# Modulation pieces moved between the passes of three feed-forwards

### What does this kernel compute?

```python
mod_x = (silu(c) @ w_mod[l] + b_mod[l]).reshape(bsz, 9, 1, d)       # w_mod[l]: 1024 x 9216
mod_c = (silu(c_ctx) @ w_mod[l] + b_mod[l]).reshape(1, 9, 1, d)
def sandwich_in(h, m, sub, p):
    return rms_norm(h, p['norm_pre'][sub]) * (1 + m[:, 3*sub+1]) + m[:, 3*sub]
def swiglu(h, wg, wu, wd):                                          # d_ff = 2752
    return (silu(h @ wg) * (h @ wu)) @ wd
def ffn_sub(h, m, sub, j, p):
    y = swiglu(sandwich_in(h, m, sub, p), p['w_gate'][j], p['w_up'][j], p['w_down'][j])
    return h + 0.5 * m[:, 3*sub+2] * rms_norm(y, p['norm_post'][sub])
```

### Which lines change?

The four feed-forwards are (0, 0), (0, 1), (1, 0) and (1, 1), as (layer, which of its two). The table of the first stays. In (0, 1) and (1, 0), which share one table, the 8 pieces of group 0's UP pass go to its DOWN pass (from 8 to 12 pieces, now from step 1 on) and to the last step of the DOWN passes of groups 1 and 2 (2 each). In (1, 1) the 8 pieces of group 0's UP pass go to its DOWN pass. Each feed-forward makes as many pieces as before (72, 72, 16), in the same order.

```diff
@@ -395,10 +395,9 @@
     (0, 0): {(0, UP): [2, 2, 2, 2, 0, 0], (0, DOWN): [0, 2, 2, 2, 2, 2, 2, 2], (1, UP): [2, 4, 2, 2, 2, 4, 2, 4, 2, 2],
              (1, DOWN): [2, 2, 0, 2, 2, 2, 2, 2], (2, UP): [2, 2, 2, 2, 2], (2, DOWN): [2, 2, 2, 2, 2, 2, 2, 0],
              (3, UP): [2, 2, 2, 2, 2, 0, 0]},
-    (0, 1): {(0, UP): [2, 2, 2, 2, 0, 0], (0, DOWN): [0, 0, 0, 2, 2, 2, 2, 0], (1, UP): [2, 2, 2, 2, 2],
-             (1, DOWN): [2, 2, 2, 2, 2, 2, 2, 0], (2, UP): [2, 2, 2, 2, 2], (2, DOWN): [2, 2, 2, 2, 2, 2, 2, 0],
-             (3, UP): [2, 2, 2, 2, 0, 0, 0]},
-    (1, 1): {(0, UP): [2, 2, 2, 2, 0, 0], (1, UP): [2, 2, 2, 2, 0, 0, 0, 0, 0, 0]},
+    (0, 1): {(0, DOWN): [0, 2, 2, 2, 2, 2, 2, 0], (1, UP): [2, 2, 2, 2, 2], (1, DOWN): [2, 2, 2, 2, 2, 2, 2, 2],
+             (2, UP): [2, 2, 2, 2, 2], (2, DOWN): [2, 2, 2, 2, 2, 2, 2, 2], (3, UP): [2, 2, 2, 2, 0, 0, 0]},
+    (1, 1): {(0, DOWN): [0, 0, 2, 2, 2, 2, 0, 0], (1, UP): [2, 2, 2, 2, 0, 0, 0, 0, 0, 0]},
 }
 MOD_AT[1, 0] = MOD_AT[0, 1]
```

### What does the profiler show before the change?

One profiled execution on the slowest core, in us unless ns is written; L12 is line 12 of the kernel. 1 busy time (PEld: TensorE's weight loads), 2 busy tenths in 40 slices (PEclk: granted clock), 3 DMA queues, 4 the chain that ended last, 5 costly groups with the idle time before them and its releaser, 6 DMA issues.

```text
span 2919.8 us, 44695 instructions
## 1 busy us (share of the span) xinstructions
PE 2775.6 (95%) x17096; PEld 2649.4 (91%) x17096; DVE 2024.1 (69%) x3481; ACT 1095.6 (38%) x1888; POOL 805.3 (28%) x619
## 2 busy tenths in 40 slices
PE   6999999999999889999999899999999998899998
PEld 5999999988878889999999899999978877899997
DVE  4877889657345768989886789889656447664334
ACT  3312324453443452324245233324444534522233
POOL 2700313240043275312225821313240123400002
PEclk8999999999999999999999999999999999999999
DMA  6454443442211342443434433443542412453333
GB/s 231 136 154 134 128 130 94 144 149 56 89 55 33 109 152 76 128 137 91 136 100 144 134 113 102 131 129 87 152 133 58 127 36 81 133 144 89 93 93 111
DMA packets 468063, 332.24 MB, mean 114 GB/s; under 512 B 36118, under 2 KB 419452, under 8 KB 467340
## 3 DMA queue, kind: packets, MB, share of 16 engines
q1 hardware_dynamic: 459280, 304.65, 35.8%
q10 hardware_dynamic: 8572, 24.74, 2.3%
HBM read 312.11 MB, written 17.22 MB: 113 GB/s over the span
## 4 chain that ended last, share of the span: by engine, by line
PE 73%; DVE 12%; POOL 4%; ACT 4%; issue 4%; DMA 1%; SPq 0%; POOLq 0%; ACTq 0%; DVEq 0%
PE ps L2282 21%; PE ps L2284 21%; PE ps L2283 21%; POOL scr L842 3%; ACT wsp L1061 2%; DVE wsp L1581 2%; DVE macc L1624 2%; PE ps L2710 2%; PE ps L2685 1%; PE ps L2686 1%; DVE hn L1687 1%; POOL wsp L851 1%; ACT hn L1112 1%; PE ps L2697 1%; PE ps L2344 1%
## 5 line engine op out<-in xcount | busy, mean ns | idle before, releaser
L2282 PE MATMUL ps<-hn,wsp 128*128 128x384 f32 (+1 forms) x2400 | 785.7, 327 | 38.4 <-DVE hn L1687 19.3
L2283 PE MATMUL ps<-hn,wsp 128*128 128x384 f32 (+1 forms) x2400 | 776.3, 323 | 0.0
L2284 PE MATMUL ps<-hn,wsp 128*128 128x384 f32 (+1 forms) x2400 | 775.9, 323 | 0.0
L1581 DVE TENSOR_TENSOR wsp<-raw,wsp 128x1024 fp32r<-128x1024 f32 (+2 forms) x304 | 349.7, 1150 | 325.0 <-ACT wsp L1061 323.4
L2282 PEld LDWEIGHTS ps<-hn,wsp 128*128 128x128 f32 x2400 | 459.9, 192 | 56.8 <-issue 23.3
L1061 ACT ACTIVATE wsp<-raw 128x1024 fp32r<-128x1024 f32 (+2 forms) x344 | 324.9, 945 | 470.8 <-PE ps L2284 255.4
L2283 PEld LDWEIGHTS ps<-hn,wsp 128*128 128x128 f32 x2400 | 461.0, 192 | 0.0
L2284 PEld LDWEIGHTS ps<-hn,wsp 128*128 128x128 f32 x2400 | 460.4, 192 | 0.0
L2282 PE MATMUL ps<-aT,wsp 128*128 128x384 f32 (+1 forms) x1344 | 439.8, 327 | 16.6 <-DVE wsp L1581 5.6
L2284 PE MATMUL ps<-aT,wsp 128*128 128x384 f32 (+1 forms) x1344 | 433.7, 323 | 0.0
L2283 PE MATMUL ps<-aT,wsp 128*128 128x384 f32 (+1 forms) x1344 | 433.7, 323 | 0.0
(11 more groups left out here) (288 smaller groups left out, 4847.2 us busy)
## 6 DMA issues: line engine op xcount, KB each, us to landing
modw<-in_w_mod SPq DMA_DIRECT2D x144, 512.0 KB, 3.8
raw<-in_ffn_w_gate SPq DMA_DIRECT2D x188, 256.0 KB, 3.4
raw<-in_ffn_w_up SPq DMA_DIRECT2D x188, 256.0 KB, 4.1
raw<-in_ffn_w_down SPq DMA_DIRECT2D x96, 256.0 KB, 3.1
raw<-in_ffn_w_down SPq DMA_DIRECT2D x128, 192.0 KB, 2.8
raw<-in_w_in SPq DMA_DIRECT2D x96, 256.0 KB, 3.0
raw<-in_w_out SPq DMA_DIRECT2D x64, 256.0 KB, 3.1
spill<-xT ACTq DMA_DIRECT2D x4, 3072.0 KB, 9.5
```

What stands on the lines that cost most here:

```text
L1581: dve.tensor_tensor(wsp[:, t % 2, 1, 0:width], raw[:, t % RAW, 0:width], wsp[:, t % 2, 0, 0:width].bitcast(F32), ALU.subtract).then_inc(wl ...
L2282: pe.matmul(dst, w(0), x(0), start=first, stop=False)
L2283: pe.matmul(dst, w(0), x(1), start=False, stop=False)
L2284: return pe.matmul(dst, w(1), x(0), start=False, stop=last)
```

### How long did it take before?

| what | value |
|---|---|
| median of 3 runs | 2919.39 us |
| profiled execution, its own time | 2921.65 us |
| its span | 2919.8 us, mean granted clock 0.979 |
| PE busy | 2775.6 us (95%) |
| VectorE (DVE) busy | 2024.1 us (69%) |
| ScalarE (ACT), GpSimd (POOL) busy | 1095.6 us (38%), 805.3 us (28%) |
| DMA | 332.24 MB, mean 114 GB/s |
| modulation multiply-adds, L1624 | x448, 348.2 us, mean 836 ns |
| chain that ended last: PE, DVE, POOL | 73%, 12%, 4% |

### What was expected?

PE was taken to bound the kernel where the change acts, VectorE mattering only where PE meets it at a pass's end. Terms -2.5 + 18.4 + 4 + 3 + 3 gave +25.9 us, shaded a little to 2943 us, range 2924 to 2957.

### Faster or slower?

Run time went up by 1.4%.

The changed kernel takes 2960.05 us, the median of 4 runs (2956.95 to 2962.54), against 2919.95 us before (also the median of 4 runs, one more than in the first table); the ratio is 1.0137, 95% interval 1.012 to 1.0155. It is 40.1 us slower, beyond the forecast range.

The account below looks back on a forecast made before the run.

Parts of the forecast that it names:

- The sign and the places: Slower by over 0.2%, chance 0.87; cost at the last step of down passes 1 and 2 in (0,1) and (1,0).
- the sum: Whole kernel: -2.5 + 18.4 + 4 + 3 + 3 = +25.9 us.
- Four times 4.6 is 18.4 us: Ends of down passes 1 and 2 in (0,1) and (1,0): filled last steps cost 4.6 us each, as in (0,0).
- 1 to 3 us, twice: After down pass 2, TensorE's transposes wait for the eighth piece, now on the last step: 1 to 3 us, twice.
- The mechanism: At the filled last steps: modulation step, then SyncE issuing the modulation load before the next tiles, then a 7.12 us transfer.
- Group 0's down passes: 6 us were forecast: 12 pieces instead of 8: about 1.5 us each in (0,1) and (1,0), about 3 us in (1,1).
- as forecast (1.5 us): Group 0's down pass in (0,1) and (1,0): two more steps hold both split and modulation, about 1.5 us each pass.
- In (1,1), where 3 us were forecast: Group 0's down pass: four steps with 2.7 us more overrun by some 1.1 us each, about 3 us after slack.
- The gain of 2.5 us: Group 0's pass ends: three waits for a yF copy behind the unit's reduction, and a little before, worth 2.5 us.
- The way to the other side: The last steps' loads find slack and cost nothing; kernel about 2915 us; faster by over 0.2%: chance 0.05.

### Why was the prediction wrong?

The sign and the places were right, the sizes too small: +26 us was the sum, +40.1 us the result. A feed-forward has four groups, 0 to 3, each with a gate-and-up pass and a down pass of eight steps; "down pass 1" is that of group 1, and (0,1) is the second feed-forward of layer 0.

**Main cause.** The last steps of down passes 1 and 2 in (0,1) and (1,0), which the change fills with two pieces each, cost 32.3 of the 40.1 us. With them empty again and all else as changed, the kernel took 2927.8 us; with them alone filled, 2953.22 us against 2920.95. The sum had 22.4 us for these four ends, 9.9 too few. The other 7.9 us, all that group 0 lost less what it gained, stood in the sum with 3.5.

**"Four times 4.6 is 18.4 us" for the ends of these passes**, before the transposes, was about right where it could be checked by itself: after passes 1 the traces show 6.4 and 3.9 us. It had been read from (0,0), whose pass 1 ends in the same way, so it holds VectorE's work there as well as the late tiles.

**The step that failed: "1 to 3 us, twice" for TensorE's transposes after passes 2.** In the traces those ends lose 9.2 us each, where 6.6 were forecast (4.6 and 2), about 4 us more than the ends of pass 1. With the transposes moved behind the fourth product of the next pass, and nothing else, they lost 4.2 and 5.7 us. The kernel's median fell by 5.7 us, from 2960.05 to 2954.33 us; with SyncE issuing the modulation load behind the next pass's first tiles, so that these come early, in both kernels, the same move took off 13.0 us (2948.92 to 2935.92). The sum had 4 us. So what the transposes cost depends on what else is late, and the first of these figures still lies inside the stated 2 to 6 us. The estimate took the eighth piece to be late by its own length. But its multiply-adds stand in VectorE's program behind two splits that wait for late tiles. VectorE and then TensorE in the changed kernel at the end of (0,1)'s pass 2:

```profile
1422.30 1.27 DVE L1591 TENSOR_TENSOR wsp<-raw,wsp 128x512 fp32r<-128x512 f32 x1 [2.54 <-ACT wsp L1074]
1425.52 0.94 DVE L1591 TENSOR_TENSOR wsp<-wsum,wsp 128x512 fp32r<-128x512 f32 x1 [1.96 <-ACT wsp L1074]
...
1426.85 3.28 DVE L1623 SCALAR_TENSOR_TENSOR macc<-modw,silc,macc 128x512 f32<-128x512 f32 x4
```

```profile
1430.19 1.97 PE L2343 MATMUL ps<-cst,macc 128*128 128x128 f32 x8 [6.35 <-DVE macc L1623]
```

Behind so long a stop TensorE's clock was low as well: the windows of the changed kernel there, with the granted clock third from the end of each row, show it at 0.63 of full speed, so partly at 1.2 GHz, with 17 matmuls in 4 us and then 25.

```profile
1432.00:1436.00 4.00, 4.00 (x17) 4.00 (x17) 0.00 (x0) 0.38 (x1) 1.24 (x1) 0.63 0.32 113
1436.00:1440.00 4.00, 4.00 (x25) 4.00 (x24) 2.03 (x4) 1.36 (x4) 0.69 (x1) 1.00 0.00 0
```

**The mechanism was half right.** The prediction gave the cost to the chain from a multiply-add over SyncE's modulation load to late tiles. That chain is there. But with the load put ahead of the tiles in the kernel before, and no pieces in the last step, the kernel took only 2.5 us more: VectorE had idle time in which to wait. With the steps filled, this is what the four ends cost:

| tiles | transposes | by the medians, us | by the traces, us |
|---|---|---|---|
| late | in place (the change) | 32.3 | 28.7 |
| late | later | 26.5 | 18.1 |
| early | in place | 21.1 | 15.6 |
| early | later | 8.1 | 6.3 |
| late, last steps empty | in place | 2.5 | 3.1 |

The medians are taken against the kernel with empty last steps (2927.8 us), in the last row against the kernel before. Neither part alone explains the time, and by either column late tiles and filled steps together (26.5 or 18.1 us) cost more than the two by themselves (8.1 and 2.5, or 6.3 and 3.1 us). Late tiles are costly because the new multiply-adds stand behind the first two splits in VectorE's program and ahead of the third, and TensorE's transposes wait for the last of them: it is the queue that they form.

**Group 0's down passes: 6 us were forecast, 9.7 us measured** (3.2, 3.2 and 3.4 us in the traces). Two things make up the 3.2 us in (0,1) and in (1,0). Some 1.6 us come where a step holds two splits and modulation, as forecast (1.5 us): TensorE waits there three times, 0.9 us in all, for the copy that frees its accumulator, where it did not wait before. The other 1.5 us were not forecast: a fourth such wait, of 1.2 us, stands ahead of the last step. There the end of a modulation unit has moved to the middle of the pass, and the unit's reduction delays the multiply-adds of step 6, which then take 4.81 us instead of 3.78, since more of them run beside GpSimd's sums. The kernel with only the last steps filled, whose two-split steps hold no modulation, has that wait as well (1.25 us) and not the other three. In (1,1), where 3 us were forecast, VectorE is busy 22.24 of 27 us where it was 14.49. No run took one of these passes back alone, so these causes are the traces' and not a run's.

**The gain of 2.5 us came to 0.6 us.** The wait for the yF copy at the start of (0,1)'s first down pass, 0.56 us, is gone as forecast. But the wait just ahead of it, for aT, the input of the down pass, grew from 1.12 to 1.85 us. TensorE in the changed kernel:

```profile
1139.05 0.63 PE L2363 MATMUL ps<-aT,wsp 128*128 128x384 f32 x2 [1.85 <-DVE aT L1782]
```

The unit's transposes, 1.1 us, had run just before, while the aT was made; now they run where TensorE does not wait. The work is only moved, and its place is empty.

**The way to the other side** (the loads find slack and cost nothing) was partly true: for the loads alone there is slack. It is the work that comes with them that uses it up.

### What carries over to other kernels?

A piece of filler work costs little in mid-pass and much at a boundary where the next pass needs its first operands: look at what the filler stands in front of in every queue it touches (the load queue, the vector engine, the matmul engine), since small delays that stand in one line cost more than their sum: late tiles alone 2.5 us, filled steps alone 8.1, the two together 26.5, and 32.3 with TensorE's transposes in the line. A similar place in the same kernel gives a good price, but only for what it shares with the new one. Before moving work off an engine, ask whether that engine would otherwise be waiting there.

### What did the runs show of the hardware?

Four multiply-adds of 128x512 took 2.73 us with GpSimd idle and 5.83 us while GpSimd summed tiles of the same size, and GpSimd's operation took 1.62 to 1.80 us there against 1.28 us with VectorE idle. In the kernel with the modulation loads behind the tiles, single multiply-adds of VectorE took 1.77 and 1.76 us, not 0.74, beside two of GpSimd's sums:

```profile
1294.03 1.77 DVE L1626 SCALAR_TENSOR_TENSOR macc<-modw,silc,macc 128x512 f32<-128x512 f32 x1
1295.73 1.76 DVE L1626 SCALAR_TENSOR_TENSOR macc<-modw,silc,macc 128x512 f32<-128x512 f32 x1
```

The sums, 1293.64 and 1295.22 us with 1.62 and 1.73, end at 1295.26 and 1296.95 us, and each multiply-add ends 0.54 us behind one of them; the second sum ends 1.15 us behind the first multiply-add. The two engines go in turn, as if each waited for the other's operation to end.

This is also why VectorE's busy time fell by 26.8 us while the kernel became slower. In the kernel before, the 14 multiply-adds of 128x512 (beside two plain multiplies) in group 0's gate-and-up pass of (0,1) ran while GpSimd worked without a break on operations of 128x384, and took twice their time alone (duration in ns, least, median and most):

```profile
L1624 DVE SCALAR_TENSOR_TENSOR macc<-modw,silc,macc x14: 1501/1504/1507, 1103.7 to 1132.7; 128x512 f32<-128x512 f32 x14
```

The change moves them to places where most take 0.74 us; with the same 14 in (1,0) that is some 21 us. It is no gain for the kernel, for TensorE was busy throughout those passes.

The Trainium skill says the same in "SBUF — State Buffer", section "Who interferes with whom": a VectorE instruction with two SBUF inputs contends with a GpSimd instruction that reads SBUF. These multiply-adds have two such inputs, and the rows agree. For VectorE's two-port modes the Trainium skill, in the same section, has the later of the two fully blocked for the whole of the other's instruction; these rows have that shape for an instruction with two inputs.
